# Mixture-of-experts stage of a two-part transformer kernel: four 32 KB stores per block of rows become one 128 KB store

## The chip, the core and the metric

The kernel runs on one core of one Trainium2 chip. The metric is the device time of the whole program in microseconds (us), the median of the runs. The engines are named as in the profile: PE (TensorE), PEld (its weight loads), DVE (VectorE), ACT (ScalarE), POOL (GpSimd) and SP (SyncE, which here only issues DMAs). ACT and POOL issue some DMAs as well. All DMAs of the core run on the same 16 DMA engines.

## The reference, cut to what matters

The program computes a first model block (two layers of feed-forward, mixer, feed-forward and a gated projection, 256 tokens of width 1024) and then a second one of two layers, each an attention followed by a hierarchical mixture of experts. Everything is float32. The change lies in the mixture of experts of the second block's first layer, which has 512 tokens (256 of the sequence and 256 of the context):

```python
def _hier_moe(t, wr_g, br_g, wr_e, br_e, w_gate, w_up, w_down):
    ...
    expert = (g[:, None] * EXPERTS_PER_GROUP + top_i).reshape(-1)   # 2 of 32 experts for each token
    ...
    def expert_block(args):
        x_blk, e = args
        hidden = jax.nn.silu(x_blk @ w_gate[e]) * (x_blk @ w_up[e])
        return hidden @ w_down[e]

    yb = lax.map(expert_block, (xb, blk_e)).reshape(cap, d)
    out = jnp.zeros((n_tok + 1, d), t.dtype).at[buf_tok].add(yb * buf_w[:, None].astype(yb.dtype))
```

Each expert has three weight matrices of 2 MB (1024 by 512, 1024 by 512, 512 by 1024). The 1024 assignments (512 tokens, two experts each) are grouped by expert; each token's output is the weighted sum of its two experts' rows.

## The kernel before, in words

**Blocks.** In this layer the rows of an expert are handled in blocks of BL = 32 rows, and the number of blocks of each expert is only known on the chip: every engine reads the first block of expert e and of expert e + 1 into registers and runs a hardware loop over g, the block's number, between them. There are 47 blocks over the 32 experts in the profiled run. A block's intermediate results lie folded over the 128 partitions: G = 4 groups of 32 partitions, each with a quarter (W = 256 columns) of the 1024 output columns. So partition 32 q + r holds columns 256 q to 256 q + 255 of row r.

**One block on each engine.** PE multiplies the block's rows with gate and up (L2274), picks the rows of the next block out of the tokens with a 0/1 matrix (L2249), turns the hidden values (L2281) and the next rows (L2575), and multiplies with down (L2289). Before that last product it waits until ACT has emptied the PSUM bank of the block before (`y_ready`). ACT computes silu (L2304), copies the picked rows (L2306), calls `act_store_rows` for block g - 1, and then copies the down product of block g from PSUM into half of `yring`, a ring of two (L2309). DVE does the products and copies between (L2343, L2346, L2325, L2237). L2292 marks an expert's end for SP.

**The stores.** `act_store_rows` writes block g - 1 to the DRAM buffer `ybuf` (the trace calls it expert_out), which has a row of 1024 floats for every assignment. It first waits until the copy of block g - 1 is in the ring, and then until all earlier stores have landed (`y_out`), so that the ring's other half may be written again. Then it issues four DMAs, one for each q: 32 partitions by 256 columns to 32 rows of `ybuf` at column 256 q, each adding 16 to the semaphore. A last call after the loops stores the last block, so there are 48 calls (the first one writes the ring's initial content to rows that nobody reads).

**The weights.** SP issues the three 2 MB loads of expert e once L2292 of expert e - 3 has passed (L1890), into nine slots, so up to three experts are loaded ahead. Gate and up are loaded as 16,384 bytes for each of 128 partitions, down as 4,096 bytes for each of 128 partitions and four parts. After the last two experts SP issues the next attention's weights (L1354).

**The end of the stage.** `pool_experts` on POOL waits until all stores have landed (L2356), runs one small operation (L2357) and issues eight indirect DMAs (L2360), which gather the two rows of each token from `ybuf`; ACT, DVE and PE combine them (L2368, L2377, L2383). The second layer's mixture of experts sums in PSUM and stores nothing to `ybuf`.

**Semaphore counts.** `m.step(name, g, i, per)` is a wait for g * per + i + 1; the 1 comes from an initial increment of each of these semaphores by DVE.

**Small loads at the start.** `act_setup` (L324) loads eighteen small tables from ACT's queue, each with one partition per row of 128 floats: g_mla_q has 6 rows, g_mla_kv 4, w_conv 12, each g_ffn, g_mix, g_ple and norm table 16, final_g, c and c_ctx 8 each, a_subln_g 1, mod_b 96. One more load (L326) brings a_lam to 128 partitions.

Of the kernel before, what the change touches and what calls it, by code (L numbers as in the profile page):

```python
# [2005 lines left out]
def first_block(k, m, e, engine):  # L2006

    nc, last = k.nc, MAXROWS // m.BL
    loaded = nc.values_load(m.ibase[0:1, e:e + 1], engines=(engine,), min_val=0, max_val=last, skip_runtime_bounds_check_because="sums of block counts")
    held = nc.alloc_registers(f"first_block{nc.next_id()}", engines=(engine,))  # L2010
    nc.regs_alu(held, loaded, 0, op=ALU.max)
    return nc.snap(held, min_val=0, max_val=last)
# [282 lines left out]
def act_experts_picked(k, m):  # L2295
    act, s, ps, l, BL, W = k.nc.scalar, k.s, k.ps, m.l, m.BL, m.W
    act.wait_ge(*s["r_dve"].at(l, "based"))
    act.wait_ge(*m.step("x_picked", 0, 1, 1))
    act.activation(m.xe, ps[:, 1, 0:256], ACT.Copy).then_inc(m.n["x_out"].sem, 1)
    for e in range(NE):  # L2300
        with act.Fori(first_block(k, m, e, ENG.Activation), first_block(k, m, e + 1, ENG.Activation)) as g:
            act.wait_ge(*m.step("gated", g, 1, 1))
            act.wait_ge(*m.step("hidden", g, 0, 1))
            act.activation(m.sil, ps[:, 0, 0:m.F], ACT.Silu).then_inc(m.n["silu"].sem, 1)  # L2304
            act.wait_ge(*m.step("x_picked", g, 2, 1))
            act.activation(m.xe, ps[:, 1, 0:256], ACT.Copy).then_inc(m.n["x_out"].sem, 1)  # L2306
            act_store_rows(k, m, g)
            act.wait_ge(*m.step("down", g, 1, 1))
            act.activation(m.yring[:, bass.ds((g & 1) * W, W)], ps[:, 3, 0:W], ACT.Copy).then_inc(m.n["y_ready"].sem, 1)  # L2309
    act_store_rows(k, m, first_block(k, m, NE, ENG.Activation))  # L2310


def act_store_rows(k, m, g):

    act, BL, W = k.nc.scalar, m.BL, m.W
    act.wait_ge(*m.step("y_ready", g, 0, 1))
    act.wait_ge(*m.step("y_out", g, 0, 64))
    for q in range(4):
        act.dma_start(k.ybuf[bass.ds(g * BL, BL), W * q:W * q + W], m.yring[BL * q:BL * q + BL, bass.ds(((g + 1) & 1) * W, W)]).then_inc(m.n["y_out"].sem, 16)  # L2319


def dve_picked_turned(k, m, g):
# [28 lines left out]
def pool_experts(k, m):  # L2351
    pool, s, l = k.nc.gpsimd, k.s, m.l
    pool.wait_ge(*s["r_dve"].at(l, "based"))
    total = first_block(k, m, NE, ENG.Pool)
    pool.wait_ge(*s["moe_ended"].at(l, "expert", NE - 1))
    pool.wait_ge(*m.step("y_out", total + 1, 0, 64))  # L2356
    pool.tensor_tensor(m.nb, m.nb, m.nb, ALU.add).then_inc(*s["pool_ended"].up(l))  # L2357
    for t in range(m.nt):
        for i, home in enumerate((m.rows, m.g2)):
            pool.indirect_dma_start(home[:, t, :], None, k.ybuf, bass.IndirectOffsetOnAxis(ap=m.idest[:, i, t:t + 1], axis=0)).then_inc(*s[f"gathered{t}"].up(l, i))  # L2360
# [576 lines left out]
def pool_program(k, ms):  # L2937
    pool, s = k.nc.gpsimd, k.s
    pool_setup(k)
    ready = first_x(k)  # L2940
    for l in range(DEPTH):
        pool_prepare(k, l, "ffn0", ready)
        pool_prepare(k, l, "mix", added_before(k, l, "ffn0"))
        pool_mixer(k, l)
        pool_prepare(k, l, "ffn1", added_before(k, l, "mix"))
        pool_prepare(k, l, "ple", added_before(k, l, "ffn1"))
        ready = added_before(k, l, "ple")
    pool_pair_squares(k, ms[0])
    pool_experts(k, ms[0])
# [36 lines left out]
```

## Time and profile before

| | |
|---|---|
| median of three runs | 3052.24 us (3048.70 to 3053.93) |
| the profiled execution | 3052.24 us, of which the span from the first to the last instruction is 3050.9 us |
| PE busy | 2681.6 us, 88% of the span |
| ACT busy | 481.6 us, 16% |
| DMA | 226 GB/s on average; about 386 GB/s in the changed stage |
| the changed stage | from 1799.5 us to 2316.5 us of the span, 517 us |

The span is cut in stretches by what the code does; the changed stage begins with the first block's product and ends when POOL sees the last store landed. Busy shares over the whole span say little of it, because the first block of the model (up to about 1400 us) is bound by PE and both mixtures of experts move 192 MB of weights each.

### The profile page before, as it was taken

The page shows a single profiled execution, that of the slowest core. Times are in us where ns is not written, and L with a number is a line of the kernel's source. Part 1 is how long each engine was busy: PE and PEld are TensorE (multiplying, and loading weights), DVE is VectorE, ACT ScalarE, POOL GpSimd, SP SyncE. Part 2 cuts the span into 40 slices and gives each one's busy share as a digit, 9 for nine tenths or more (in the row PEclk, how much of TensorE's full clock was granted, in tenths as well). Part 3 has the DMA queues.
Part 4 walks back from the last instruction along what each step waited for, and adds up shares of the span by engine and source line. Part 5 has one row for each costly group of instructions (what it writes and reads, how often), then busy time and mean ns, then how long its engine had stood idle before and what let it go on. Part 6 is the DMA issues. An engine that isn't in the chain of part 4 may idle for free.

```text
span 3050.9 us, 57138 instructions
## 1 busy us (share of the span) xinstructions
PE 2681.6 (88%) x24486; PEld 1990.2 (65%) x24486; DVE 750.2 (25%) x2036; ACT 481.6 (16%) x1179; POOL 103.3 (3%) x144
## 2 busy tenths in 40 slices
PE   8999999999999999997997888887774998777766
PEld 7888688887888788884444556665552566554444
DVE  2002520023002520013117421111113153332223
ACT  2001310011001310012006320110002052000001
POOL 1001010011001010010000000000001000000000
PEclk9999999999999999998999999999986999999999
DMA  7544474546553466535210049899996114999997
GB/s 263 184 161 129 144 253 166 180 142 214 165 181 111 161 235 202 186 112 189 85 56 28 31 182 414 346 362 420 421 420 225 60 56 173 405 419 419 420 419 309
DMA packets 254651, 689.99 MB, mean 226 GB/s; under 512 B 15119, under 2 KB 148958, under 8 KB 238046
## 3 DMA queue, kind: packets, MB, share of 16 engines
q1 hardware_dynamic: 237696, 674.96, 58.6%
q10 hardware_dynamic: 15582, 7.61, 0.9%
q8 instruction: 173, 2.83, 0.4%
q0 software_dynamic: 1152, 4.19, 0.3%
q14 instruction: 48, 0.39, 0.0%
HBM read 669.95 MB, written 16.78 MB: 225 GB/s over the span
## 4 chain that ended last, share of the span: by engine, by line
PE 69%; DMA 17%; DVE 6%; issue 3%; ACT 3%; ACTq 2%; POOL 0%; SPq 0%; DVEq 0%
PE ps L663 18%; PE ps L674 10%; DMA arena<-in_moe_w_up 10%; DMA expert_out<-arena 7%; PE ps L1443 6%; PE ps L2607 3%; PE ps L1489 2%; PE ps L894 2%; PE ps L687 2%; PE ps L2274 2%; PE ps L1054 2%; PE ps L2030 2%; ACTq L2319 2%; PE ps L2568 1%; PE ps L2631 1%
## 5 line engine op out<-in xcount | busy, mean ns | idle before, releaser
L663 PE MATMUL ps<-arena 128*128 128x256 f32 x2560 | 568.6, 379 | 3.5 <-DVE arena L745 3.5
L663 PEld LDWEIGHTS ps<-arena 128*128 128x128 f32 x2560 | 483.0, 189 | 73.8 <-issue 4.1
L674 PE MATMUL ps<-arena 128*128 128x256 f32 x1408 | 318.0, 379 | 0.0
L674 PEld LDWEIGHTS ps<-arena 128*128 128x128 f32 x1408 | 264.9, 189 | 46.2 <-issue 8.4
L2274 PE MATMUL ps<-arena 128*32 128x128 f32 x6016 | 192.9, 286 | 55.3 <-issue 53.4
L2274 PEld LDWEIGHTS ps<-arena 128*32 128x32 f32 x6016 | 178.3, 115 | 64.2 <-issue 60.4
L2607 PE MATMUL ps<-arena 128*32 128x128 f32 x4096 | 139.8, 295 | 74.7 <-issue 72.9
L1443 PE MATMUL ps<-arena 128*128 128x512 f32 (+2 forms) x512 | 192.8, 548 | 11.3 <-ACT arena L1390 11.2
L787 DVE TENSOR_TENSOR arena<-arena,ps 128x256 f32<-128x256 f32 x76 | 32.1, 422 | 638.4 <-ACT arena L755 633.8
L2607 PEld LDWEIGHTS ps<-arena 128*32 128x32 f32 x4096 | 126.2, 119 | 82.6 <-issue 81.7
L1443 PEld LDWEIGHTS ps<-arena 128*128 128x128 f32 (+1 forms) x512 | 89.5, 180 | 104.7 <-issue 97.4
L755 ACT ACTIVATE arena<-ps 128x256 f32<-128x256 f32 x76 | 29.2, 384 | 675.1 <-PE ps L663 675.1
L2249 PE MATMUL ps<-arena 128*32 128x256 f32 x1536 | 102.4, 397 | 9.8 <-issue 6.8
L2289 PE MATMUL ps<-arena 128*32 128x256 f32 x1504 | 100.5, 406 | 4.1 <-issue 3.8
L2343 DVE TENSOR_TENSOR arena<-arena,ps 128x128 f32<-128x128 f32 x47 | 13.5, 288 | 360.0 <-ACT arena L2304 360.0
L2631 PE MATMUL ps<-arena 128*32 128x256 f32 x1024 | 63.8, 388 | 35.6 <-DVE arena L2719 35.6
L2249 PEld LDWEIGHTS ps<-arena 128*32 128x32 f32 x1536 | 58.9, 114 | 35.2 <-issue 11.8
L532 POOL TENSOR_TENSOR arena<-arena 128x256 f32<-128x256 f32 x64 | 42.8, 670 | 1081.4 <-DVE arena L500 1072.9
L894 PE MATMUL ps<-arena 128*128 128x256 f32 x352 | 77.4, 379 | 0.0
L2289 PEld LDWEIGHTS ps<-arena 128*32 128x32 f32 x1504 | 50.6, 114 | 38.1 <-issue 17.0
L2568 PE MATMUL ps<-arena 128*32 128x256 f32 x528 | 68.4, 638 | 8.0 <-issue 4.7
L894 PEld LDWEIGHTS ps<-arena 128*128 128x128 f32 x352 | 66.3, 189 | 9.5
(441 smaller groups left out, 2988.3 us busy)
## 6 DMA issues: line engine op xcount, KB each, us to landing
arena<-in_moe_w_gate SPq DMA_DIRECT2D x64, 2048.0 KB, 23.0
arena<-in_moe_w_up SPq DMA_DIRECT2D x64, 2048.0 KB, 24.7
arena<-in_moe_w_down SPq DMA_DIRECT2D x64, 2048.0 KB, 29.5
arena<-in_mod_w SPq DMA_DIRECT2D x24, 2048.0 KB, 13.2
arena<-in_w_gate SPq DMA_DIRECT2D x44, 1024.0 KB, 5.5
arena<-in_w_up SPq DMA_DIRECT2D x44, 1024.0 KB, 8.1
arena<-in_w_down SPq DMA_DIRECT2D x44, 1024.0 KB, 4.9
arena<-in_w_in SPq DMA_DIRECT2D x12, 1024.0 KB, 6.0
```

The lines of the kernel that those rows point to most:

```text
L663: last = pe.matmul(k.ps[:, T % 4, off:off + S], w[:, t, T % 2 * P:(T % 2 + 1) * P], h[:, t, :], start=(t == 0), stop=(t == KT - 1), skip_g ...
L674: last = pe.matmul(acc[:, t, :], d[:, T % 2, t * P:(t + 1) * P], k.hid[:, T % 4, :], start=(T == 0 and t % 2 == 0), stop=end, skip_group_c ...
L687: last = pe.matmul(k.ps[:, T, off:off + S], w[:, t, T * P:(T + 1) * P], k.hu[:, t, :], start=(t == 0 and off == 0), stop=(t == KT - 1), sk ...
L894: last = pe.matmul(dst, w[:, t, j * P:(j + 1) * P], src[:, t, :], start=(t == 0), stop=(t == KT - 1), skip_group_check=True)
L1054: last = pe.matmul(k.banks(4, 4, S)[:, j, :], w[:, t, (j % 2) * P:(j % 2 + 1) * P], k.y[:, t, :], start=(t == 0), stop=(t == KT - 1), skip ...
L1443: last = pe.matmul(k.ps[o:o + m, j % 4, 0:ntok], w[:, t, c0:c0 + m], k.h2[:, t, 0:ntok], start=(t == 0), stop=(t == KT - 1), tile_position ...
L2249: last = k.nc.tensor.matmul(k.ps[32 * q:32 * q + 32, 1, 0:256], m.pick[:, t, :], m.rows[:, t, 256 * q:256 * q + 256], start=(t == 0), stop ...
L2274: last = pe.matmul(ps[BL * q:BL * q + BL, 0, a:a + F], m.xeT[:, t, :], wv[:, t, F * q:F * q + F], start=(t == 0), stop=(t == KT - 1), tile ...
L2289: last = pe.matmul(ps[BL * q:BL * q + BL, 3, 0:W], m.hT[:, f, :], wd[:, f, W * q:W * q + W], start=(f == 0), stop=(f == 3), tile_position= ...
L2568: last = k.nc.tensor.matmul(k.ps[32 * q:32 * q + 32, bank, 0:256], m.pick[:, t, :], rows, start=(t == 0), stop=(t == 1), tile_position=(0, ...
L2607: last = pe.matmul(ps[BL * q:BL * q + BL, 0, a:a + F], m.xeT[:, t, :], wv[:, t, F * q:F * q + F], start=(t == 0), stop=(t == KT - 1), tile ...
L2631: last = pe.matmul(ps[BL * q:BL * q + BL, 3, 0:W], m.hT[:, f, :], wd[:, f, W * q:W * q + W], start=(f == 0), stop=(f == 3), tile_position= ...
```

## The change

The four DMAs of `act_store_rows` become one. It writes to the same places: the target is the 32 rows of `ybuf` seen as [q, row, column] with q outermost (4 by 32 by 256), and the source is all 128 partitions of the ring's half. The DMA adds 16 to `y_out` where the four together added 64, and the two waits for that semaphore count by 16.

```diff
@@ act_store_rows
     act.wait_ge(*m.step("y_ready", g, 0, 1))
-    act.wait_ge(*m.step("y_out", g, 0, 64))
-    for q in range(4):
-        act.dma_start(k.ybuf[bass.ds(g * BL, BL), W * q:W * q + W], m.yring[BL * q:BL * q + BL, bass.ds(((g + 1) & 1) * W, W)]).then_inc(m.n["y_out"].sem, 16)
+    act.wait_ge(*m.step("y_out", g, 0, 16))
+    act.dma_start(k.ybuf[bass.ds(g * BL, BL), :].rearrange("s (q w) -> q s w", q=4), m.yring[:, bass.ds(((g + 1) & 1) * W, W)]).then_inc(m.n["y_out"].sem, 16)
@@ pool_experts
-    pool.wait_ge(*m.step("y_out", total + 1, 0, 64))
+    pool.wait_ge(*m.step("y_out", total + 1, 0, 16))
```

## Rows read from the trace of the kernel before

**Rows 1.** By stretch: engines' busy us, granted PE clock, DMA share, GB/s.
```profile
1799.50:1834.00 34.50, 31.15 (x768) 23.22 (x772) 6.53 (x24) 3.80 (x11) 0.00 (x0) 1.00 0.66 259
1834.00:2087.00 253.00, 215.01 (x5089) 164.40 (x5081) 42.47 (x153) 24.89 (x75) 0.00 (x0) 0.96 0.94 379
2087.00:2311.00 224.00, 159.22 (x3381) 117.54 (x3380) 30.86 (x108) 19.11 (x55) 0.00 (x0) 0.90 1.02 414
```

**Rows 2.** Chain that ended last, 1805 to 1900 (start, us, what).
```profile
1808.10 3.49 PE ps L2274 x128
...
1814.27 1.85 PE ps L2289 x30
...
1822.60 1.85 PE ps L2289 x30
...
1834.41 11.06 DMA expert_out<-arena
1845.80 0.33 ACTq L2319
...
1847.34 11.15 DMA expert_out<-arena
1858.82 0.34 ACTq L2319
...
1860.37 6.87 DMA expert_out<-arena
```

**Rows 3.** The same chain later, where weights bind.
```profile
2094.94 25.77 DMA arena<-in_moe_w_up
...
2122.02 5.28 PE ps L2274 x124
...
2293.47 6.55 PE ps L2274 x128
```

**Rows 4.** ACT's waits, 1834 to 2087: who for whom, total us, times, longest.
```profile
ACT arena L2309 <- issue: 174.1, 22, 11.3
...
ACT arena L2309 <- DMA expert_out<-arena: 12.6, 2, 6.3
```

**Rows 5.** The stores' line over the whole span: ns min/median/max; landing in us.
```profile
L2319 ACTq DMA_DIRECT2D expert_out<-arena x192: 327/328/1583, 1805.4 to 2311.1; - x192
...
DMA to landing us min/median/max: 1.5/5.9/11.2
```

**Rows 6.** DMA queues, 1799.5 to 2316.5: packets, MB, share of 16 engines.
```profile
q1 hardware_dynamic: 29094, 192.30, 91.0%
q10 hardware_dynamic: 9216, 6.30, 3.9%
```

**Rows 7.** ACT's queue alone, 1813.5 to 1817, no weights in flight.
```profile
q10 hardware_dynamic: 192, 0.13, 14.7%
```

**Rows 8.** DMA queues, 1838 to 1844, gate and up in flight.
```profile
q1 hardware_dynamic: 204, 2.40, 94.1%
q10 hardware_dynamic: 154, 0.10, 5.3%
```

**Rows 9.** DMA queue and issues in the first 60 us (KB each, landing).
```profile
q10 hardware_dynamic: 670, 0.29, 1.8%
...
arena<-in_g_ffn_pre ACTq DMA_DIRECT2D x2, 8.0 KB, 3.7
...
arena<-in_g_mla_kv ACTq DMA_DIRECT2D x1, 2.0 KB
```

**Rows 10.** ACT's sequence in two blocks: start, us, instruction, idle before.
```profile
1813.78 1.87 ACTq L2319 DMA_DIRECT2D expert_out<-arena  x4
...
1845.80 1.87 ACTq L2319 DMA_DIRECT2D expert_out<-arena  x4
1847.88 0.39 ACT L2309 ACTIVATE arena<-ps 128x256 f32 x1 [6.99 <-issue]
```

**Rows 11.** SP's waits, 1799.5 to 2311.
```profile
SPq L1890 <- PE ps L2292: 399.9, 29, 27.5
```

## The prediction

> **What bounds the kernel now.** I read the stretches first, since the change acts only in the first mixture of experts. From 1799.5 to 2316.5 us the DMA engines are nearly full: share 0.94 from 1834 to 2087 and 1.02 from 2087 to 2311 [rows 1]. PE is busy 215 of 253 us in the one and 159 of 224 in the other, so the stage is not PE's. Then the chain of waits, which gives three regimes. Up to 1834 two down products start 8.33 us apart (1814.27, 1822.60): PE's own pace, with hardly any weights in flight. From 1834 to about 2087 the chain consists of stores: ACT issues, a store lands 11.06, 11.15 or 6.87 us later, ACT issues again 0.3 us after that [rows 2]. The waits confirm it: the copy of the down product (L2309), which is behind the wait in ACT's sequence, had ACT idle for 174.1 us there, 22 times; the view says "issue", because four issues follow the landing, and 12.6 us more are put down to the store itself [rows 4]. From about 2087 it is the loads: 25.77 us for an up matrix from issue to landing, then PE's product [rows 3]. SP waited 399.9 us for ended experts in the stage, so a slower block also issues weights later [rows 11].
>
> The stage takes 517 us for 47 blocks, 11.0 us each. By queue: weights (q1) take 91.0% of each DMA engine's time, 470 us or 10.0 us a block; the stores (q10) 3.9%, 20.2 us or 0.42 us for each of 48 [rows 6]. The 9216 packets of q10 are 48 x 192, and 192 = 128 rows of 1 KB + 64 completions, 16 for each of four DMAs. So each of 16 engines handles 8 rows and 4 completions of a block: 12 entries.
>
> **What an entry waits for.** Without weights in flight a block's 192 packets pass within a 3.5 us window, at 14.7% of it [rows 7]. With gate and up in flight, 154 of them took 6 us, 9.6 on each engine: 0.62 us for each entry, while q1 moved packets of 11.8 KB on average (2.40 MB by 204) [rows 8]. The engines then alternate: one store entry, one weight packet, and the store pays for the weight packet in front of it. Check: from the issue at 1845.80 to the landing at 1858.49 are 12.7 us; 12 entries make 7.5, the three later issues 1.5, and 3.7 remain for the first entry's start and the last one's completion.
>
> **The change, part by part.** Removed: three of four issues, some 0.5 us each (four in 1.87 us [rows 10]), and 48 of 64 completions or more. Rows and bytes stay. The waits are the same events counted differently: still for all earlier stores. Behind ACT's wait stand the issue, the copy L2309, and the next silu; for the copy PE's next down product waits, for silu DVE's L2343. POOL's wait at the end stays one landing, 5 us now.
>
> What decides is over how many engines the one DMA is spread. The loads of the first 60 us show how a DMA is spread. Eighteen tables and a_lam have 431 rows. If every DMA used 16 engines, 19 x 16 = 304 completions would make 735 packets. The queue shows 670, so 239 completions. This is exactly what comes out if a DMA of 6, 4, 12, 8, 8, 8 or 1 rows uses that many engines (47) and one of 16, 96 or 128 rows uses 16 (12 x 16 = 192). The view also gives 3.7 us to landing for g_ffn_pre, 16 rows, and none for g_mla_kv, 4 rows: it has that figure only where 16 completions came [rows 9]. The new DMA's target begins with 4 (q) and its source with 128 partitions. In the rows both sides of a DMA agree, so they don't show which side counts here; between 4 and 16 engines I take 4, the smaller leading count being all that can be handed out whole, one q to each.
>
> The Trainium skill, "DMA: Bandwidth & Descriptors", section "Why a DMA increments its semaphore by 16 and not by 1", has it so: the number of engines is the largest one up to 16 that divides the slowest dimension of both sides. The 670 packets agree; for 4 against 128 it gives 4, on the lowest-numbered engines each time, the sum below; by a rule that looked at the source alone it would be the second rival's sum.
>
> With four engines each has 32 rows and a completion in a block, 33 entries where it had 12. Terms for these four, which every weight load also needs (each load ends when its slowest engine ends):
> 1. Weights: 10.0 us a block, as now.
> 2. Rows: four times 0.42 = 1.7 us a block. The bound of a full engine is so 11.7 us, 550 us for the stage.
> 3. Alternation: q1's 29094 packets are 38.7 for each engine and block (1819 in the stage), 33 store entries a block are 1551. So nearly each weight packet has a store entry behind it, and a store that starts with weights queued lasts about until a block's worth of weights has passed. Where it meets gate and up (0.62 us) 33 entries take 20 us; where it meets down or nothing, much less, but then PE's 8.33 us is the floor, so long ones are not made up.
> 4. Gap: after a landing nothing of the stores is queued until ACT has issued again (0.33 us, 1858.49 to 1858.82) and the first row starts. Below: the shortest landing, 1.5 us [rows 5], so 1.8 us; above: the 3.7 us found above, so 4.0. Weights that pass in the gap are taken from those that the store would have waited for, but turns without them come only when the weight queue is empty, that is, when the engine loses the time anyway.
>
> Period: 10.0 + 1.7 + 1.8 = 13.5 us. Bounds: 11.7 (gap fully used) and 15.7 (gap 4.0, nothing used). I take 13.5, between them: the gap is short where no weights stand ahead of the first row, and the long drains of gate and up are what PE's floor keeps from being made up. 47 x 13.5 = 635 us against 517: +118 us. Saved issues are in it (one issue in the gap, not four). The last store lands beside small loads as now: 0 to +3 us. The issue itself may be held: 0.33 us now, up to 1.58 [rows 5]; it is off the sum. PE's clock was granted 0.90 to 1.00 here; a product behind a long wait took 5.28 or 6.55 us [rows 3], up to 3 us over the 3.49 of one at full clock [rows 2], and 8.33 + 3 still lies under 13.5, so a lower clock is covered; were it not, it cost up to 3 us a block. Everything after the stage only shifts: the second layer has no such stores. The profiled execution equals the median (3052.24), so 3052 + 118 = 3170 us.
>
> **Rivals.**
> - *Sixteen engines after all (faster).* Decided by whether the source's 128 sets the spread. A block then has 9 entries for 12 and one issue for four: 3 x 0.62 + 1.5 = 3.4 us less in each store-bound block, some 23 of them (253 us by 11.0). It can't all come: the engines are 94% full there, so at most 6% of 253 us, 15 us, is to be had, and after 2087 nothing. 3037 us (3030 to 3046). For it: the chain; against: the count of 239. The same skill page, section "Rules for kernel authors", advises to join small transfers into a large one; 32 KB to 128 KB is such a case, and by it this rival would win.
> - *Four engines, but rows pass in groups.* If several rows of one DMA go through between two weight packets, only the four engines' load counts: (1.7 - 0.42) x 47 = 60 us, less up to 20 us that the engines idle now (4% of 517). 3092 to 3112, say 3100 us. Against it: 0.62 us for every single entry, though no engine there had more than two rows of one DMA in a row.
> - *No difference.* Sixteen engines, and the load bound eats all of the gain: 3046 to 3058 us.
> - *Everything worse.* Four engines, gaps of 4 us not used: 47 x 15.7 = 738, 3273 us. It would need ACT to be held in the issue as well.
>
> **How the numbers follow.** Forecast (four engines, alternation) 0.74; grouped rows 0.08; everything worse 0.05; sixteen engines 0.10; no difference 0.03. The range leaves out the two last and the worst: from the full-engine bound, 3052 + 33 = 3085, to 3235, which is 14.9 us a block, most of the way to the upper bound. A measurement of this kernel tells about 0.2%, 6 us, from no change. Slower: 0.74 + 0.08 + 0.05 = 0.87; same 0.03; faster 0.10.
>
> **What the changed kernel's profile would show.** Spread: q10 has 48 x (128 + 4) = 6336 packets in the stage on four engines, 48 x (128 + 16) = 6912 on sixteen; and the stores' group has no landing figure. Alternation: in a window with gate and up in flight, four engines pass 6.5 rows a us in all (24 to 26 with sixteen engines); single stores of 20 us in the chain, ACT idle ahead of L2309 for most of the stage. Stage: about 635 us, DMA share down from 0.96 to 0.78, since the same work stands in a longer time and 12 engines wait for four. Pace: first stores, before the weights return, still near 8.3 us a block. Wrong would be the forecast if the packets say sixteen, or if rows come faster than one for each weight packet, or if the time lies in the loads (L1890's landings) with ACT's wait short: then the four engines' load alone counts.

## The result, and the profile after

The changed kernel takes 3107.16 us (3104.22 to 3108.44) against 3052.68 us (3048.70 to 3053.93), four runs each: slower by 54.5 us, ratio 1.0179, 95% interval 1.0162 to 1.0197. The forecast was 3170 us with a range of 3085 to 3235. The direction is right, but the loss is 54.5 us where the sum gave 118 us, so the forecast was wrong in size.

The profiled execution took 3099.9 us (span 3098.6). Here are the same stretches as in [rows 1] and one more (engines' busy us, granted PE clock, DMA share, GB/s):

```profile
1799.50:1834.00 34.50, 31.62 (x782) 23.34 (x774) 6.60 (x24) 4.18 (x12) 0.00 (x0) 1.00 0.72 284
1834.00:2087.00 253.00, 200.38 (x4533) 146.32 (x4537) 40.38 (x142) 23.14 (x69) 0.00 (x0) 0.90 0.84 336
2087.00:2311.00 224.00, 158.91 (x3316) 114.92 (x3305) 27.65 (x98) 16.04 (x50) 0.00 (x0) 0.84 0.90 371
2311.00:2364.00 53.00, 24.29 (x442) 18.02 (x442) 5.14 (x18) 3.08 (x9) 0.00 (x0) 0.77 1.00 384
```

The DMA share fell from 0.94 to 0.84 and from 1.02 to 0.90, and the stage goes on for another stretch. Its ends can be read off two instructions, the first product with gate and up and the first gather (the two lines' own views):

```profile
L2274 PE MATMUL ps<-arena x6016: 269/272/423, 1792.1 to 2344.4; 128*32 128x128 f32 x195
```

```profile
L2359 POOL DMA_INDIRECT arena<-expert_out,arena x8: 933/937/1124, 2367.3 to 2376.2; - x8
```

From 1792.1 to 2367.3 are 575 us, where the kernel before took 517: 58 us more. After the gathers' start 731.3 us remain (734.3 before), and the part ahead of the stage was 7.5 us shorter in this execution. In the profiles of this study the stage began between 1792 and 1801 us with the code ahead of it unchanged; so I compare stages, and totals by their medians. Each stage time below is read from one execution. Where the second layer did the same work, a kernel's distance from the kernel before agrees within 5 us between the stage and the median, so I read nothing into smaller differences.

The stores' own line and ACT's queue in the stage, for [rows 5] and [rows 6] (packets, MB, share of 16 engines):

```profile
L2318 ACTq DMA_DIRECT2D expert_out<-arena x48: 576/1071/1205, 1798.0 to 2357.5; - x48
```

```profile
q1 hardware_dynamic: 30094, 194.27, 83.1%
q10 hardware_dynamic: 6336, 6.29, 3.3%
```

6336 packets are 48 x (128 + 4): four engines, as forecast, and no landing figure stands under the line, as in [rows 9] for the loads on fewer than sixteen engines. The bytes are the same.

The chain that ended last and ACT's waits (the latter from 1795 to 2380), for [rows 2] and [rows 4]:

```profile
1815.32 12.44 DMA expert_out<-arena
1828.08 14.53 DMA expert_out<-arena
1842.93 16.54 DMA expert_out<-arena
1859.78 15.63 DMA expert_out<-arena
1875.73 1.07 ACTq L2318
...
1888.16 12.63 DMA expert_out<-arena
```

```profile
ACT arena L2309 <- DMA expert_out<-arena: 276.3, 26, 15.4
...
ACT arena L2309 <- issue: 58.3, 7, 14.3
```

A block's store had landed 7 to 11 us after the last of its four issues; now it lands 12 to 17 us after its only one. But the chain also shows a place where the next store follows quickly: ACT's own sequence there (start, us, what, idle before) is

```profile
1875.73 1.07 ACTq L2318 DMA_DIRECT2D expert_out<-arena  x1
1877.02 0.38 ACT L2309 ACTIVATE arena<-ps 128x256 f32 x1 [14.05 <-DMA expert_out<-arena]
...
1879.37 0.58 ACTq L2318 DMA_DIRECT2D expert_out<-arena  x1
...
1888.16 1.08 ACTq L2318 DMA_DIRECT2D expert_out<-arena  x1
```

Two stores are issued 3.6 us apart and the next 8.8 us later. That is one of seven such places in the stage. Each comes after two to seven long stores: by then the loaded weights have run out, because SP waits for an expert's end, and two stores find hardly any weights in flight.

The price of an entry can be read off ACT's queue where only this store is under way: first 2101 to 2103 us, where one weight load ends and the next begins, then 2103.1 to 2105.7 us, where these four engines still have 16 KB packets, and then 2109 to 2111 us, with the 4 KB packets of a down matrix:

```profile
q10 hardware_dynamic: 16, 0.02, 2.3%
```

```profile
q10 hardware_dynamic: 16, 0.02, 1.8%
```

```profile
q10 hardware_dynamic: 40, 0.04, 5.8%
```

On four engines these are 0.5, 0.65 and 0.20 us for each row. The last two fit one weight packet and one row in turn: a 16 KB packet takes 0.61 us in the median, a 4 KB packet 0.16 us and a row 0.05 us.

The forecast had no separate term for the time before the first row. The store issued at 2096.66 us has no packet in the first 3.7 us (first line: all queues from 2096.66 to 2100.4 us), while the one issued at 1875.73 us, with hardly any weights in flight, has all its 132 packets within 3.3 us (second and third line: 1875.73 to 1879 us):

```profile
q1 hardware_dynamic: 131, 1.65, 104.6%
```

```profile
q10 hardware_dynamic: 132, 0.13, 13.6%
q1 hardware_dynamic: 16, 0.05, 3.8%
```

The 48 stores all fall into these two kinds: 32 have their first row 3.8 to 4.7 us after the start of the issue, 16 after 1.2 to 1.4 us. So a long store of 12 to 17 us is some 4 us of weights alone and then 33 turns.

### The profile page after: what moved, and what is told of

The parts are those of the page before. It is cut to its first block, busy times and chain, and to the rows that moved or that the text cites. A ratio compares the mean times of both kernels' runs of the same rounds, so it can differ in the third digit from the quotient of the medians.

```text
span 3098.6 us, 56706 instructions
## 1 busy us (share of the span) xinstructions
PE 2686.1 (87%) x24486; PEld 1989.3 (64%) x24486; DVE 751.0 (24%) x2036; ACT 480.4 (16%) x1179; POOL 103.3 (3%) x144
## 4 chain that ended last, share of the span: by engine, by line
PE 66%; DMA 22%; DVE 6%; ACT 3%; issue 2%; ACTq 1%; POOL 0%; SPq 0%; DVEq 0%
PE ps L663 18%; DMA expert_out<-arena 15%; PE ps L674 10%; DMA arena<-in_moe_w_up 7%; PE ps L1443 6%; PE ps L2606 3%; PE ps L1489 2%; PE ps L894 2%; PE ps L687 2%; PE ps L1054 2%; PE ps L2030 2%; PE ps L2567 1%; PE ps L2274 1%; PE ps L2630 1%; PE ps L2412 1%
## 5 line engine op out<-in xcount | busy, mean ns | idle before, releaser
L663 PEld LDWEIGHTS ps<-arena 128*128 128x128 f32 x2560 | 483.7, 189 | 73.1 <-issue 4.1
L674 PEld LDWEIGHTS ps<-arena 128*128 128x128 f32 x1408 | 265.4, 189 | 45.6 <-issue 8.4
L2289 PE MATMUL ps<-arena 128*32 128x256 f32 x1504 | 119.5, 469 | 0.8 <-issue 0.8
L2342 DVE TENSOR_TENSOR arena<-arena,ps 128x128 f32<-128x128 f32 x47 | 13.5, 288 | 413.4 <-ACT arena L2304 413.4
L2249 PE MATMUL ps<-arena 128*32 128x256 f32 x1536 | 100.0, 391 | 8.1 <-issue 5.0
L2281 PE MATMUL ps<-arena 128*128 128x128 f32 x47 | 17.9, 380 | 96.8 <-DVE arena L2342 96.8
L2630 PE MATMUL ps<-arena 128*32 128x256 f32 x1024 | 62.1, 381 | 35.7 <-DVE arena L2718 35.7
L2281 PEld LDWEIGHTS ps<-arena 128*128 128x128 f32 x47 | 7.3, 155 | 117.7 <-DVE arena L2342 106.5
```

The lines of the kernel that those rows point to most:

```text
L663: last = pe.matmul(k.ps[:, T % 4, off:off + S], w[:, t, T % 2 * P:(T % 2 + 1) * P], h[:, t, :], start=(t == 0), stop=(t == KT - 1), skip_g ...
L674: last = pe.matmul(acc[:, t, :], d[:, T % 2, t * P:(t + 1) * P], k.hid[:, T % 4, :], start=(T == 0 and t % 2 == 0), stop=end, skip_group_c ...
L2249: last = k.nc.tensor.matmul(k.ps[32 * q:32 * q + 32, 1, 0:256], m.pick[:, t, :], m.rows[:, t, 256 * q:256 * q + 256], start=(t == 0), stop ...
L2289: last = pe.matmul(ps[BL * q:BL * q + BL, 3, 0:W], m.hT[:, f, :], wd[:, f, W * q:W * q + W], start=(f == 0), stop=(f == 3), tile_position= ...
L2630: last = pe.matmul(ps[BL * q:BL * q + BL, 3, 0:W], m.hT[:, f, :], wd[:, f, W * q:W * q + W], start=(f == 0), stop=(f == 3), tile_position= ...
```

## The experiments

All times are medians against the kernel before on the same chip. "Stage" is from the first gate and up product to the first gather in the profiled execution: 517 us before, 575 us changed. There were two theories at the start. In A the four engines are simply full, with weights and rows, and only their load counts. In B each of the 33 entries waits behind a weight packet, and ACT's wait for the store sets the pace.

**Sixteen engines for one DMA.**

```diff
-    act.dma_start(k.ybuf[bass.ds(g * BL, BL), :].rearrange("s (q w) -> q s w", q=4), ...
+    act.dma_start(k.ybuf[bass.ds(g * BL, BL), :].rearrange("s (q w) -> (s q) w", q=4), ...
```

> The changed kernel's single store with the target seen as 128 rows of 256 columns in one piece, so both sides lead with 128; bytes, row size, waits and issue count are those of the changed kernel. It changes the computation: a block's quarters land in another order within the same 128 KB of the buffer, so the gathered rows are other ones. If the spread over four engines is the cause of the loss (theory A, and theory B below), this store uses sixteen engines, its queue moves 48 x 144 = 6912 packets in the stage, and the time is at or a little under the kernel before, 3035 to 3053 us. If the single issue or its wait were the cause, it stays at 3107 us.

Measured: 3030.02 us, ratio 0.9938 (0.9922 to 0.9955), stage 493.8 us. Its queue and its store's line:

```profile
q10 hardware_dynamic: 6912, 6.29, 3.7%
```

```profile
L2318 ACTq DMA_DIRECT2D expert_out<-arena x48: 345/350/371, 1804.2 to 2286.4; - x48
...
DMA to landing us min/median/max: 1.7/7.9/10.5
```

The same bytes, rows and waits in one issue, spread over sixteen engines, win back the whole loss and, against the kernel before, 23 us of stage more. The spread is the cause of the loss; joining the four DMAs is a gain by itself.

**Rows of 64 B.**

```diff
-    ...rearrange("s (q w) -> q s w", q=4), m.yring[:, bass.ds(((g + 1) & 1) * W, W)])
+    ...rearrange("s (q w) -> q s w", q=4)[:, :, 0:16], m.yring[:, bass.ds(((g + 1) & 1) * W, 16)])
```

> The changed kernel with only the first 16 of each quarter's 256 columns stored: still 128 rows over four engines, 33 entries on each, but 64 B in a row instead of 1 KB. The other columns are left out of the result. Theory A (the four engines are full: weights 473 us plus rows 76 us in the stage, and the store's waits are made up elsewhere): without the rows' 76 us the stage falls from 569 to about 490 to 510 us and the whole to 3030 to 3050 us. Theory B (each of 33 entries waits for a weight packet, and ACT's wait for that sets the pace, as forecast): the number of entries is the same, so the time stays near 3107 us, at least 3095 us.

Measured: 3075.99 us, ratio 1.0082 (1.0065 to 1.0100), stage 539.1 us. Neither theory: of the stage's loss of 58 us, 36 go with the bytes and 22 stay with the number of entries (by the ratios of the totals, some 30 and 25). ACT's waits in the stage say where those are (276.3 and 58.3 us in the changed kernel):

```profile
ACT arena L2309 <- DMA expert_out<-arena: 215.6, 20, 14.2
...
ACT arena L2309 <- issue: 39.9, 7, 11.6
```

**Two engines.**

```diff
-    act.wait_ge(*m.step("y_out", g, 0, 16))
...
+    act.wait_ge(*m.step("y_out", g, 0, 32))
+    for i in range(2):
+        act.dma_start(k.ybuf[bass.ds(g * BL, BL), 2 * W * i:2 * W * i + 2 * W].rearrange("s (q w) -> q s w", q=2),
+                      m.yring[64 * i:64 * i + 64, bass.ds(((g + 1) & 1) * W, W)]).then_inc(m.n["y_out"].sem, 16)
```

> The changed kernel's store cut into two DMAs of two quarters each (64 partitions to 2 x 32 rows), same places and bytes. If the leading count of the target sets the spread, each runs on two engines, the same two, and the queue moves 48 x (128 + 4) = 6336 packets. Theory A: these engines carry 473 us of weights and 152 us of rows, 625 us, at 97% 645 us for the stage, 76 us more than the changed kernel: about 3183 us. Theory B: 66 entries on an engine in a block against some 39 weight packets: all the weights pass inside the stores and the gaps come on top, a stage of 47 x 15.2 = 715 us or more, at least 3250 us.

Measured: 3197.88 us, ratio 1.0482 (1.0465 to 1.0500), stage 665.0 us. The chain:

```profile
1819.24 24.86 DMA expert_out<-arena
...
1845.65 4.72 DMA expert_out<-arena
...
1851.42 8.31 DMA expert_out<-arena
...
1861.30 24.19 DMA expert_out<-arena
```

The queue moved 6336 packets again, now 48 x 2 x (64 + 2): two engines for each DMA. The chain has stores of 25 us, each followed by two short ones. The total is 15 us over theory A's number and 52 us under B's: long waits are followed by blocks with hardly any weights in flight, and the load of the two engines is the greater part. If they carried as much of the weights as the mean engine, 482 us of weights and 161 of rows (321.6 us of packets over two engines) make 643 of 665 us.

**Rows of 2 KB.** The first try at a better kernel.

```diff
+            for q in range(4):
+                home = slice(BL * (q // 2), BL * (q // 2) + BL)
+                last = act.activation(m.yring[home, bass.ds((g & 1) * 2 * W + W * (q % 2), W)], ps[BL * q:BL * q + BL, 3, 0:W], ACT.Copy)
+            last.then_inc(m.n["y_ready"].sem, 1)
...
+    for h in range(2):
+        act.dma_start(k.ybuf[bass.ds(g * BL, BL), 2 * W * h:2 * W * h + 2 * W], m.yring[BL * h:BL * h + BL, bass.ds(((g + 1) & 1) * 2 * W, 2 * W)]).then_inc(m.n["y_out"].sem, 16)
```

> A try at a better kernel: ACT empties the down product in four pieces of 32 partitions, two beside each other, so that the ring holds rows of 512 columns on 64 partitions, and two DMAs of 32 partitions x 2 KB store it. Each runs on sixteen engines: 6 entries on an engine in a block instead of 12 before and 33 after. ACT spends some 1.2 us more in a block on copies and saves two issues of 0.5 us against the kernel before. Theory A: only the engines' idle time of the kernel before can be won, 4% of 511 us, so 3032 to 3053 us. Theory B: each entry fewer saves up to 0.62 us in a store-bound block, 6 x 0.62 + 1 = 4.7 us, cut off by the load bound at the same 15 to 20 us; so both say 3032 to 3053 us, and over 3060 us would say that ACT's copies are on the path.

Measured: 3033.73 us, ratio 0.9949 (0.9932 to 0.9965), stage 497.8 us. It is faster than both kernels.

**No stores.**

```diff
-            act_store_rows(k, m, g)
...
-    act.wait_ge(*m.step("y_out", g, 0, 16))
+    act.wait_ge(m.n["y_out"].sem, 1)
```

> The changed kernel without the 47 stores in the loops (one store after them remains), so the experts' rows don't reach the buffer: the floor of the stage. Weights alone are 460 us on each engine in the kernels with stores. At 98% busy the stage is 470 us, against 487.5 with the flat store over sixteen engines (478 us of load): 3008 to 3018 us. If the time of the stage were PE's (47 x 8.33 = 392 us and PE's waits for weights), taking the stores' load away would give nothing more: 3030 us.

Measured: 3020.85 us, ratio 0.9907 (0.9889 to 0.9924), stage 483.9 us, of which weights fill 467.6 us of each engine. This is the floor, and the total is 3 us above the top of what I had expected.

**No wait: four engines with 1 KB, four with 64 B, and the kernel before.** The three take the second factor, ACT's wait, away; the edit is shown for the first.

```diff
-    act.wait_ge(*m.step("y_out", g, 0, 16))
-    ... m.yring[:, bass.ds(((g + 1) & 1) * W, W)])
+    ... m.yring[:, 2 * W:3 * W])
```

> The changed kernel's store (1 KB rows, four engines) from a part of the tile that nobody writes during the experts, so that ACT need not wait for earlier stores at all; the stored values are meaningless. The load on the four engines is the same, 473 + 76 us. If the load alone sets the changed kernel's stage (569 us), it stays at 549 to 569 us: 3088 to 3107 us. If ACT's wait is what costs (as the 64 B rows suggest, which brought back only 31 of 57 us), the stage can still not fall under 549 us. So both say 3088 to 3107; below 3075 would say that the four engines don't carry what I count. It is the partner of the next run.

> The 64 B rows over four engines (33 entries on each), from the part that nobody writes, without ACT's wait. Load on the four engines 469 + 17 us. With the wait this store had a stage of 533 us. If the rest of the loss there is ACT's wait for entries that stand behind weight packets, it goes: stage about 490 us, 3028 to 3040 us. If the 33 entries cost in another way (they delay the weights that they alternate with), it stays at 3065 to 3080 us.

> The kernel before with its four DMAs over sixteen engines, from the part that nobody writes, without ACT's wait; stored values meaningless. If ACT's wait was what kept the kernel before from its load bound (485 us of load in 511 us), the stage falls to about 490 us: 3026 to 3036 us, like the flat store over sixteen engines. If the four issues or the 12 entries themselves cost, it stays at 3045 to 3053 us.

Measured: totals 3110.75, 3087.24 and 3074.50 us, all over what I had written for them, and stages of 527.0, 486.0 and 492.3 us. The stages can be read off the first gate and up product and the first gather, in the same order:

```profile
L2274 PE MATMUL ps<-arena x6016: 269/272/423, 1801.1 to 2313.4; 128*32 128x128 f32 x195
L2358 POOL DMA_INDIRECT arena<-expert_out,arena x8: 933/937/1123, 2328.1 to 2337.0; - x8
```

```profile
L2274 PE MATMUL ps<-arena x6016: 269/272/423, 1799.4 to 2272.7; 128*32 128x128 f32 x195
L2358 POOL DMA_INDIRECT arena<-expert_out,arena x8: 937/941/1127, 2285.4 to 2294.3; - x8
```

```profile
L2274 PE MATMUL ps<-arena x6016: 269/272/423, 1795.5 to 2275.4; 128*32 128x128 f32 x195
L2359 POOL DMA_INDIRECT arena<-expert_out,arena x8: 937/937/1123, 2287.8 to 2296.7; - x8
```

The totals mislead: since meaningless values were stored, the second layer's routing changed. It had 5120 of the products shown below, 128 for each block, where the other kernels have 4096. That is 40 blocks for 32 (41 in the 64 B version). From its first product to the end it took 47 to 67 us more. The first line is the kernel before (2583.5 to 3050.9, 467 us), the second its version without the wait (2557.0 to 3071.7, 515 us):

```profile
L2607 PE MATMUL ps<-arena x4096: 269/272/423, 2583.5 to 3033.5; 128*32 128x128 f32 x196
```

```profile
L2606 PE MATMUL ps<-arena x5120: 269/272/421, 2557.0 to 3054.3; 128*32 128x128 f32 x197
```

The stages are not touched by that, and give the table for which the runs were made:

```
stage, us                       ACT waits   ACT doesn't wait   the wait
four DMAs, sixteen engines        517            492              25
one DMA, four engines             575            527              48
one DMA, four engines, 64 B       539            486              53
```

The load of the four engines costs 35 us (492 to 527), with nobody waiting on the semaphore. The wait costs 25 us on sixteen engines and 48 on four, 23 us more. The two parts, 35 and 23 us, make up the stage's loss of 58 by the way they are taken; each is a difference of single executions, good to some 5 us. With 64 B rows the load's part vanishes (486 against 492) and the wait's stays.

In the first of these ACT is held all the same, by its issue. The store's line of it and of the 64 B version:

```profile
L2317 ACTq DMA_DIRECT2D expert_out<-arena x48: 554/1056/12462, 1806.8 to 2319.4; - x48
```

```profile
L2317 ACTq DMA_DIRECT2D expert_out<-arena x48: 554/1048/1177, 1805.0 to 2278.7; - x48
```

The longest issue took 12.5 us, and 102.2 us of idle time ahead of L2309 are put down to "issue":

```profile
ACT arena L2309 <- issue: 102.2, 13, 12.5
```

So ACT was not free in this run. But the four engines were full: by the packets' records fewer than four packets were under way for 10 us of this stage, as in the other two runs without the wait (11 and 12 us), and for 42 us in the changed kernel's. I take the 527 us for what four full engines allow; if the held issue cost time beyond that, the load's part is smaller and the wait's larger. Their rows are 286.7 us of packets over four engines, 71.7 us; 455 us are left for weights, where the mean engine moved 466.6 in the stage: the four are at least 11 us behind with the next attention's weights, which nobody needs yet. I had counted these as part of the stage's load and so expected 549 us or more.

**Rows of 4 KB.** The second try at a better kernel: ACT's four pieces go beside each other on 32 partitions, into one buffer of 1024 columns, stored right behind the copy.

```diff
+            act.wait_ge(*m.step("y_out", g, 0, 16))
+            for q in range(4):
+                last = act.activation(m.yring[:, W * q:W * q + W], ps[BL * q:BL * q + BL, 3, 0:W], ACT.Copy)
+            last.then_inc(m.n["y_ready"].sem, 1)
+            act_store_rows(k, m, g + 1)
...
+    act.dma_start(k.ybuf[bass.ds(g * BL, BL), :], m.yring).then_inc(m.n["y_out"].sem, 16)
```

> The second try at a better kernel: ACT empties the down product in four pieces of 32 partitions beside each other, so that 32 partitions hold whole rows of 1024 columns; one buffer instead of a ring; one DMA of 32 x 4 KB right behind the copy, on sixteen engines: 3 entries on an engine in a block (6 in the two-DMA version, 12 before). The kernels with stores over sixteen engines and short drains had a stage (first gate and up product to the first gather) of 492 to 497 us, the one without stores 483 us. Expected: stage 486 to 495 us, total 3024 to 3036 us. A rival is that the single buffer makes ACT wait for the store just issued, one block later; with 3 entries of at most 0.65 us and 4 us of latency it lands within 6 us, under the 8 us of a block. If it does bind, over 3040 us.

Measured: 3029.34 us (five runs), ratio 0.9924 (0.9908 to 0.9939), stage 493.2 us. Its store's line and ACT's waits for it in the stage:

```profile
L2319 ACTq DMA_DIRECT2D expert_out<-arena x47: 321/321/377, 1805.5 to 2283.1; - x47
...
DMA to landing us min/median/max: 2.0/6.1/7.8
```

```profile
ACT arena L2310 <- DMA expert_out<-arena: 22.7, 8, 3.2
```

This is the fastest kernel of the study that computes the reference: 22 us under the kernel before, 78 under the changed one, and within 9 us of the version without stores. It isn't clear of the kernel with rows of 2 KB, whose interval overlaps. Its stage is that of the kernel before without ACT's wait (493 against 492 us), so what it wins is that wait; fewer turns, larger rows and the earlier store were changed together, and no run separates them.

**Weights in smaller packets.** Gate and up of the first mixture of experts in four parts of 4 KB for each partition, on the changed kernel and on the one before.

```diff
+        if l == 0:
+            src = w.rearrange("l e (q p j) f -> p (l e q) (j f)", q=4, p=P)[:, e * 4:e * 4 + 4, :]
+            dst = dst.rearrange("p (q d) -> p q d", q=4)
```

> The changed kernel with gate and up of the first mixture of experts loaded in four parts of 4 KB for each partition instead of 16 KB at once (the way down is loaded). They then meet other rows of the input, so the values and the second layer's routing change, and with it the second layer's number of blocks: the stage counts, not the total. Stage of the changed kernel 575 us. If a store entry waits for one weight packet whatever its size, 33 entries take 33 x 0.2 = 7 us in place of up to 13, ACT's wait shrinks, and the stage falls to what the four engines' load alone gives, 527 us plus 13 to 16 us for the slower small packets (160 ns for 4 KB against 611 ns for 16 KB): 540 to 550 us. If the packets' size has no part in it, it stays at 575 us plus those 13 to 16.

> The same edit on the kernel before (four DMAs, sixteen engines, stage 517 us); read by its stage as well. If the entries' wait for 16 KB packets is what ACT waited for (25 us of the stage, by the run without the wait), the drains fall from 12.7 us to 6 or so, under PE's 8.3 us of a block, and the stage is 492 us plus 13 to 16 us for the small packets: 503 to 510 us. If size has no part, 530 us or more.

Measured on the changed kernel: 3088.84 us, ratio 1.0126 (1.0108 to 1.0144), stage 553.6 us; on the one before: 3039.93 us, ratio 0.9969 (0.9958 to 0.9979), stage 506.1 us. The number of blocks in the second layer stayed 32 in both, against what I had written, so the totals count too. Although the weights' time on each engine rose from 478 to 501 us (changed) and from 470 to 483 us (before), both stages got shorter, by 22 and 11 us. Long stores are gone; the chain of the first, then the landing of the stores in the second:

```profile
1820.76 11.04 DMA expert_out<-arena
...
1832.12 10.65 DMA expert_out<-arena
...
1843.10 12.08 DMA expert_out<-arena
```

```profile
DMA to landing us min/median/max: 1.5/4.9/6.2
```

What an entry pays is the time of the weight packet ahead of it. The 4 us ahead of the first row stay (3.8 to 4.6 us in most stores), so they don't go by the size of the packets. The changed kernel with small packets is near its load: 501 + 287.6 / 4 = 573 us would be more than the 554 of the stage, so weights of the next attention are late again.

## Why the prediction was right or wrong

**What bounds the kernel.** Right: a chain of stores, then of loads. Without the wait the kernel before is 25 us faster in its stage, so the chain of stores was real.

**The spread.** Right: 6336 packets. The choice between 4 and 128 was open by the rows. It is now shown by this run, by the one with 128 on both sides (6912 packets, sixteen engines) and by the one with 2. Where the count was small it stood on the target's side; no run has it on the source's side alone.

**Alternation.** Right as a mechanism: 0.65 us for each row behind 16 KB packets, 0.20 us behind 4 KB packets, and shorter stores with smaller weight packets. Single stores took 12 to 17 us where I had written 20, because part of their rows stand behind the down matrix.

**The sum.** Here it failed. I had added three terms to a period: weights 10.0 us, rows 1.7 and a gap of 1.8, 13.5 us in all. The first two are the bound of a full engine, 550 us for the stage; the gap adds 85 us, 635 us together. Measured were 575 us, 12.2 us a block. The run on four engines without ACT's wait stands for the first part: 527 us, 23 less. What the wait added was 48 us, 1.0 us a block, 37 less than the gap term.

The larger miss is the gap term, and the step that failed is the reason for adding it whole. This was that turns without weights "come only when the weight queue is empty, that is, when the engine loses the time anyway", and that PE's 8.33 us is a floor, "so long ones are not made up". The traces show otherwise. After a landing the next row comes not 1.8 but some 4 us later, and weights fill that time (104.6% in the line above). And when the weights have run out, stores are issued 3.6 and 8.8 us apart, 12.4 us for two blocks. PE had the next product ready while ACT stood at the wait, so a block after a long store costs less than PE's pace. A wait is made up, in part, up to what the full engines allow. The wait was also not new: 25 us of it were in the kernel before.

The rows' term was too high in its effect on the end. The four engines did carry 56 us more of rows (75.8 against 20.0, for 59 in the sum), but the stage without waits grew by 35. By the counts some 10 us of the rest went into idle time that the engines had (492.3 less 462.5 of weights and 19.8 of rows), and the other part into weights that were late without anyone waiting; no run isolates either.

The issue was mis-sized too, with less weight: one issue of the new DMA took 1.07 us in the median and not 0.33, so the change saved 0.8 us of issue in a block and not 1.5.

**The rivals.** "Rows pass in groups" gave 3100 us, near the truth by its number, and is false as a mechanism: the rows pass one by one, and 23 of the 58 us come from ACT's longer wait for them. "Sixteen engines" was capped at 15 us of gain; when it was built it gave 19 us in the total and 23 in the stage. The cap counted idle time alone, and that part came out: from 1834 to 2087 us the DMA share rose from 0.94 to 1.00. The rest is load that I had held fixed: weights and rows took 483 us of each engine for 490, with fewer completions and less of the next attention's weights inside the shorter stage. This kernel did win by joining transfers, as the Trainium skill, "DMA: Bandwidth & Descriptors", section "Rules for kernel authors", advises. The same section has a rule for using all 16 engines, to put a dimension of a multiple of 16 outermost: the 128 in the target's view is that, and the two runs agree with it, 3107 us with 4 outermost and 3030 us with 128.

**The last store and the clock.** The last one landed 9.4 us after its issue for 5.1 before, 4 us where I had allowed 3. PE's granted clock fell to 0.90, 0.84 and 0.77 in the stretches of the stage (0.96 and 0.90 before), with PE waiting more. The forecast held a lower clock for covered, and no run here separates its part.

## What to carry to other kernels

Before joining DMAs, look at the leading count of the access patterns. Here a target with a leading 4 put all its rows on four engines, and in a stage whose DMA engines are full that cost more than three issues and their completions saved. Count packets in the queue to see it: rows plus one completion for each engine used. Where small stores share the engines with bulk loads, count entries for each engine times the time of one bulk packet, with some 4 us ahead of the first, and make either the entries fewer (whole rows of 4 KB) or the bulk packets smaller; but add such a wait to the engines' load only as far as the waiting engine cannot catch up.

## What the runs showed of the hardware

- Entries of two queues alternate one by one on an engine, whatever their size: a 1 KB row, itself 0.05 us, came every 0.65 us behind 16 KB packets and every 0.20 us behind 4 KB ones, and the completion packet took a turn as well (0.20 us after the last row, at 2112.64 us of the changed kernel).
- With weights in flight the first packet of a store came 3.8 to 4.7 us after the issue began in the changed kernel, and some 3.4 to 3.6 us after it in most stores on sixteen engines; with hardly any in flight it came after 1.2 to 1.4 and 0.8 to 0.9 us. I know no cause for it from these runs.
- The issue itself costs more for the narrow spread: 1.07 us in the median for 128 KB on four engines, 0.35 us for the same bytes on sixteen, 0.55 us on two engines for half of it. I know no cause for it from these runs.
- Without the wait, an issue for four engines with 1 KB rows held ACT for up to 12.5 us; with 64 B rows, or with the wait in place, none of these issues took over 1.3 us. That earlier stores had not drained is the likely reason, not a shown one.
- ACT wrote 32 partitions of PSUM to another group of 32 partitions of SBUF in four pieces for 52 us more of ACT time in the stage (101.6 us for 49.1 in the version without the wait), and the stage was as long as with one copy and one store on sixteen engines (493.2 and 493.8 us).
